# Other places for token splits, sums and weight parts ahead of the first Strassen units

**Trace summary.** How to read it: one execution, slowest core, us unless ns; L and a number is a source line. 1 busy time by engine, 2 the same in 40 slices (tenths; PEclk the granted TensorE clock), 3 DMA queues, 4 the chain that set the end, 5 groups by cost and what they waited for, 6 DMA issues and landing times. The chain is left out here.

```text
span 2902.6 us, 60300 instructions
## 1 busy us (share of the span) xinstructions
PE 2750.4 (95%) x24505; PEld 2498.9 (86%) x24505; DVE 1880.5 (65%) x3137; ACT 1121.2 (39%) x2276; POOL 1345.9 (46%) x997
## 2 busy tenths in 40 slices
PE   5999999989998999999999998888999999999997
PEld 4887866666667989999999997878998999999996
DVE  5342245578884786778765578887487777766555
ACT  4511026622224653343421235765464334432112
POOL 2411137733324634555535534775644456554521
PEclk8999999999999999999999999999999999999998
DMA  8546400077752423335447643101332244446742
GB/s 302 203 160 207 155 19 20 1 276 271 278 215 85 134 69 117 114 125 158 138 167 274 212 131 102 52 15 43 112 106 84 90 158 130 134 154 236 255 172 85
DMA packets 280781, 417.98 MB, mean 144 GB/s; under 512 B 16826, under 2 KB 200507, under 8 KB 272052
## 3 DMA queue, kind: packets, MB, share of 16 engines
q1 hardware_dynamic: 267564, 334.18, 34.8%
q0 software_dynamic: 11776, 75.50, 7.2%
q10 hardware_dynamic: 1168, 4.46, 0.4%
HBM read 318.76 MB, written 93.33 MB: 142 GB/s over the span
## 5 line engine op out<-in xcount | busy, mean ns | idle before, releaser
L944 PE MATMUL ps<-HS,w_split 128*128 128x272 f32 x1920 | 269.2, 290 | 2.7 <-ACT sg L1236 2.7
L944 PEld LDWEIGHTS ps<-HS,w_split 128*128 128x128 f32 x1920 | 250.6, 188 | 6.1 <-ACT sg L1236 5.9
L1584 POOL TENSOR_TENSOR w_split<-w_raw,w_split 128x512 fp32r<-128x512 f32 x120 | 169.4, 1424 | 171.5 <-ACT w_split L1228 171.5
L2674 PEld LDWEIGHTS ps<-HS_in,w_split 128*128 128x128 f32 x1728 | 222.1, 190 | 28.7 <-issue 18.0
L2674 PE MATMUL ps<-HS_in,w_split 128*128 128x272 f32 x1728 | 233.1, 293 | 8.5 <-DVE HS_in L2894 8.4
L919 PE MATMUL ps<-HS,w_ring 128*128 128x272 f32 x1296 | 170.6, 292 | 6.8 <-DVE HS L1954 3.8
L919 PEld LDWEIGHTS ps<-HS,w_ring 128*128 128x128 f32 x1296 | 166.5, 190 | 8.8 <-issue 6.1
L1584 POOL TENSOR_TENSOR hid<-w_raw,hid 128x512 fp32r<-128x512 f32 x80 | 110.1, 1396 | 113.9 <-ACT hid L1228 113.9
L962 PE MATMUL ps<-HS,w_ring 128*128 128x272 f32 x1152 | 158.6, 291 | 0.0
L962 PEld LDWEIGHTS ps<-HS,w_ring 128*128 128x128 f32 x1152 | 150.1, 190 | 0.6
L3935 PE MATMUL ps<-HS,w_ring 128*128 128x272 f32 x1008 | 133.3, 294 | 8.4 <-DVE Y L4458 4.5
(11 more groups left out here) (552 smaller groups left out, 6888.0 us busy)
## 6 DMA issues: line engine op xcount, KB each, us to landing
w_mod_half<-w_mod_in SPq DMA_DIRECT2D x40, 1024.0 KB, 6.3
part_spill<-Y_r SPq DMA_DIRECT2D x48, 544.0 KB, 5.2
HS<-part_spill SPq DMA_DIRECT2D x24, 1088.0 KB, 7.8
w_raw<-w_ffn_gate_in SPq DMA_DIRECT2D x44, 512.0 KB, 4.3
w_raw<-w_ffn_up_in SPq DMA_DIRECT2D x44, 512.0 KB, 4.7
w_raw<-w_ffn_down_in SPq DMA_DIRECT2D x44, 512.0 KB, 4.5
HS<-part_spill SPq DMA_DIRECT2D x24, 816.0 KB, 7.5
hid_spill<-hid SPq DMA_DIRECT2D x16, 1088.0 KB, 7.0
```

Source lines behind the costliest of these rows:

```text
L944: ins = pe.matmul(psum(U.banks(u)[b]), part_slot(j, a)[:, k, :], token_part(n, j, e)[:, k, :], start=(j < 3 and k == 0 and i == 0), stop=( ...
L1584: pool.tensor_tensor(part_slot(j, 1), part_from(j), part_slot(j, 0).bitcast(F32), ALU.subtract).then_inc(part_lo, 1)
L2674: ins = pe.matmul(bank(n), wt[:, a, k, :], HS[:, e, k, qs(q)], start=(k == 0 and j == 0), stop=(k == KD - 1 and j == 2))
```

**Starting point.**

- time, median of 3: 2902.69 us (2900.41 to 2904.57)
- the profiled execution: 2904.57 us, span 2902.6 us, mean granted clock 0.978
- busy: PE 2750.4 us (95%), DVE 1880.5 (65%), POOL 1345.9 (46%), ACT 1121.2 (39%)
- TensorE's Strassen products in unit 2 of layer 1 (L944): starts at 2206.09, 2207.60, 2209.11 us: 1.51 us apart
- first Strassen product: layer 0: 1054.54 us; layer 1: 2177.14 us

**Computes.**

```python
def swiglu(h, wg, wu, wd):
    return (jax.nn.silu(h @ wg) * (h @ wu)) @ wd

def trunk(x, c, pos, hist_a, hist_c, attend, chunk_rows, p):
    ...
        x = x + g_m * rmsnorm(y, p['norm_mix_post'][l])
        h = rmsnorm(x, p['norm_ffn_pre'][l]) * (1 + sc_f) + sh_f
        f = swiglu(h, p['w_ffn_gate'][l], p['w_ffn_up'][l], p['w_ffn_down'][l])
        x = x + g_f * rmsnorm(f, p['norm_ffn_post'][l])
```

**Modification.** In the lists of `stage_tail`:

- `token_low` for the first half of the tokens and products 1, 2 and 4 goes from VectorE to GpSimd, between `part_low(0, 2)` and `part_low(0, 3)`; product 6 stays on VectorE, ahead of unit 0. The semaphore `t_lo` is split in two.
- `sum_x(0, 3)` on TensorE goes one product earlier.
- VectorE does all four `token_sum` of the second half of the tokens before unit 0 (before: two of them), and `part_sum` 2, 4 and 1 ahead of `first_gate(0, 2)`. ScalarE's list is reordered with it.
- In all later batches ScalarE does `part_high(m + 1, 5)` and `(m + 1, 6)` at the end of the last unit of batch m instead of in the first unit of the next batch behind `copy_a`.

```diff
--- before.py
+++ after.py
@@ -362,7 +362,6 @@
 TOKEN_ROW = (0, 2, 1, 3, 4, 5, 6)
 SUM_ROW = (2, 0, 3, 1)
 FIRST_SLOT = (0, 1, 2, 5)
-TOKEN_LOWS = ((0, 1), (0, 2), (0, 4), (1, 2), (0, 6), (1, 1), (1, 4), (1, 6))
 
 
 def stage_tail(c, HS, l, w_out, spill, hid_spill, part_spill, nxt, out, ring, split, w_ahead):
@@ -413,9 +412,9 @@
         down_in = sems(nc, cm, "down_in0", "down_in1")
         hid_in = [sems(nc, cm, f"hid_in{k}_0", f"hid_in{k}_1") for k in range(NCHUNK + 1)]
         (w_hi, w_lo, computed, freed_act, y_squared, y_added, y_summed, x_late, x_scaled, h_made, h_hi, h_lo, t_made,
-         x_stored, t_hi, t_lo, first_freed, gated) = sems(
+         x_stored, t_hi, t_lo_pool, t_lo_dve, first_freed, gated) = sems(
             nc, cm, "w_hi", "w_lo", "computed", "freed_act", "y_squared", "y_added", "y_summed", "x_late", "x_scaled",
-            "h_made", "h_hi", "h_lo", "t_made", "x_stored", "t_hi", "t_lo", "first_freed", "gated")
+            "h_made", "h_hi", "h_lo", "t_made", "x_stored", "t_hi", "t_lo_pool", "t_lo_dve", "first_freed", "gated")
         y_root, y_inv, scaled, x_added, x_squared, x_acc, x_summed, x_root, x_inv, s_step = (
             sems(nc, cm, f"{name}_mix", f"{name}_ffn")
             for name in ("y_root", "y_inv", "scaled", "x_added", "x_squared", "x_acc", "x_summed", "x_root", "x_inv", "s_step"))
@@ -937,8 +936,12 @@
                 else:
                     pe.wait_ge(taken, 5 * u + j - 3)
                 pe.wait_ge(part_lo, NPROD * m + j + 1)
-                if u < 2 and j in (1, 2, 4, 6):
-                    pe.wait_ge(t_lo, TOKEN_LOWS.index((u, j)) + 1)
+                if u == 0 and j in (1, 2, 4):
+                    pe.wait_ge(t_lo_pool, {1: 1, 2: 2, 4: 3}[j])
+                elif u == 0 and j == 6:
+                    pe.wait_ge(t_lo_dve, 1)
+                elif u == 1 and j in (1, 2, 4, 6):
+                    pe.wait_ge(t_lo_dve, {1: 3, 2: 2, 4: 4, 6: 5}[j])
                 for k in range(KH):
                     for i, (a, e) in enumerate(((0, 0), (0, 1), (1, 0))):
                         ins = pe.matmul(psum(U.banks(u)[b]), part_slot(j, a)[:, k, :], token_part(n, j, e)[:, k, :],
@@ -1015,7 +1018,7 @@
                 for t in range(4):
                     if q == 0 and t == 2:
                         sum_y(3)
-                    if q == 2 and t == 0:
+                    if q == 1 and t == 3:
                         sum_x(0, 3)
                     product(U.first(t, q), KD + t, q)
             for u in range(END):
@@ -1211,9 +1214,10 @@
                 elif n == 0:
                     act.wait_ge(computed, U.first(1 if j == 2 else 2, 3) + 1)
                 elif j == 4:
-                    act.wait_ge(t_lo, TOKEN_LOWS.index((0, 4)) + 1)
+                    act.wait_ge(t_lo_pool, 3)
                 elif j == 6:
-                    act.wait_ge(t_lo, TOKEN_LOWS.index((0, 6)) + 1)
+                    act.wait_ge(t_lo_pool, 1)
+                    act.wait_ge(t_lo_dve, 1)
                 act.activation(token_part(n, j, 0), token_from(n, j), ACT.Copy).then_inc(t_hi, 1)
 
             def part_high(m, j):
@@ -1283,9 +1287,10 @@
 
                 if (u, spot) == (0, 0):
                     part_high(0, 5)
+                    token_high(1, 2)
                 if (u, spot) == (0, 1):
+                    token_high(1, 1)
                     part_high(0, 6)
-                    token_high(1, 1)
                 if (u, spot) == (0, 3):
                     token_high(1, 4)
                 if (u, spot) == (0, 4):
@@ -1311,9 +1316,6 @@
                 second = u - 3 if u >= 3 and mat and not n and U.UNIT[u - 3][1] in PAIRS else None
 
                 copy_a(u)
-                if u == U.FIRST[m] and m:
-                    part_high(m, 5)
-                    part_high(m, 6)
                 if second is not None:
                     sums_high(second, (0, 1, 2, 3))
                 first_beside(u, 0)
@@ -1339,6 +1341,9 @@
                 if late is not None:
                     sums_high(late, (2, 3))
                 finish(3)
+                if soon:
+                    part_high(m + 1, 5)
+                    part_high(m + 1, 6)
                 first_beside(u, 4)
 
             def input_high(q):
@@ -1410,28 +1415,28 @@
             root_x(0, 3)
             first_hidden(0, 1)
             first_sigmoid(1, 1)
-            for k in range(KD):
+            for k in range(4):
+                affine(3, k)
+            first_hidden(1, 1)
+            for k in range(4, KD):
                 affine(3, k)
             for r in range(2):
                 h_high(3, r)
-            first_hidden(1, 1)
-            first_sigmoid(0, 2)
             token_high(0, 1)
-            first_hidden(0, 2)
-            first_sigmoid(1, 2)
-            first_hidden(1, 2)
-            first_sigmoid(0, 3)
             part_high(0, 1)
             part_high(0, 2)
+            for f in range(2):
+                first_sigmoid(f, 2)
+                first_hidden(f, 2)
+            first_sigmoid(0, 3)
+            token_high(0, 2)
             first_hidden(0, 3)
-            token_high(0, 2)
             token_high(0, 4)
             first_sigmoid(1, 3)
+            token_high(0, 6)
+            first_hidden(1, 3)
             part_high(0, 3)
             part_high(0, 4)
-            first_hidden(1, 3)
-            token_high(0, 6)
-            token_high(1, 2)
 
             def down_high(t):
                 act.wait_ge(down_in[t % 2], 16 * (t // 2) + 16)
@@ -1584,6 +1589,11 @@
                 pool.tensor_tensor(part_slot(j, 1), part_from(j), part_slot(j, 0).bitcast(F32), ALU.subtract
                                    ).then_inc(part_lo, 1)
 
+            def token_low(j):
+                pool.wait_ge(t_hi, {1: 1, 2: 2, 4: 3}[j])
+                pool.tensor_tensor(token_part(0, j, 1), token_from(0, j), token_part(0, j, 0).bitcast(F32), ALU.subtract
+                                   ).then_inc(t_lo_pool, 1)
+
             def down_low(t):
                 w = slots[DOWN_SLOT[t]]
                 pool.wait_ge(down_hi, t + 1)
@@ -1638,7 +1648,13 @@
             early_lo(KD + 3)
             for i in range(2):
                 add_x(0, 3, i)
-            for j in range(NPROD):
+            part_low(0, 0)
+            part_low(0, 1)
+            part_low(0, 2)
+            token_low(1)
+            token_low(2)
+            token_low(4)
+            for j in range(3, NPROD):
                 part_low(0, j)
             def sums_low(u):
                 n = U.UNIT[u][3]
@@ -1776,9 +1792,9 @@
                                   ).then_inc(h_lo, 1)
 
             def token_low(n, j):
-                dve.wait_ge(t_hi, 4 + {2: 1, 1: 2, 4: 3, 6: 4}[j] if n else {1: 1, 2: 2, 4: 3, 6: 4}[j])
+                dve.wait_ge(t_hi, 4 + {2: 1, 1: 2, 4: 3, 6: 4}[j] if n else 4)
                 dve.tensor_tensor(token_part(n, j, 1), token_from(n, j), token_part(n, j, 0).bitcast(F32), ALU.subtract
-                                  ).then_inc(t_lo, 1)
+                                  ).then_inc(t_lo_dve, 1)
 
             def token_sum(n, j):
                 qa, qb = qs(2 * n), qs(2 * n + 1)
@@ -1897,16 +1913,11 @@
 
                 if (u, spot) == (0, 0):
                     token_low(1, 2)
-                if (u, spot) == (0, 1):
-                    token_low(0, 6)
-                    token_sum(1, 1)
                 if (u, spot) == (0, 2):
                     token_low(1, 1)
-                if (u, spot) == (0, 3):
-                    token_sum(1, 6)
                 if (u, spot) == (0, 4):
                     token_low(1, 4)
-                if (u, spot) == (1, 1):
+                if (u, spot) == (1, 0):
                     token_low(1, 6)
 
             def half(u):
@@ -1987,39 +1998,36 @@
             for j in (2, 4):
                 token_sum(0, j)
             first_up(0, 1)
+            first_low(0, 1)
             invert_x(0, 3)
-            first_low(0, 1)
             normal(3, 0)
             normal(3, 1)
             shift_samples()
             first_gate(1, 1)
+            token_sum(0, 1)
             first_up(1, 1)
-            token_sum(0, 1)
+            first_low(1, 1)
             h_low(3, 0)
             h_low(3, 1)
-            first_low(1, 1)
-            first_gate(0, 2)
-            first_up(0, 2)
             token_sum(0, 6)
-            first_low(0, 2)
             part_sum(0, 2)
             part_sum(0, 4)
-            first_gate(1, 2)
-            first_up(1, 2)
             part_sum(0, 1)
-            token_low(0, 1)
-            first_low(1, 2)
+            for f in range(2):
+                first_gate(f, 2)
+                first_up(f, 2)
+                first_low(f, 2)
+                token_sum(1, 2 + 2 * f)
             first_gate(0, 3)
+            token_sum(1, 1)
             first_up(0, 3)
-            token_sum(1, 2)
             first_low(0, 3)
-            token_low(0, 2)
             first_gate(1, 3)
+            token_sum(1, 6)
```

(3 more changed lines are left out.)

**Effect.** New time over old: 1.0108, so slower.

| | before | after |
|---|---|---|
| time, median | 2903.63 us (2900.41 to 2905.38) | 2933.49 us (2925.85 to 2936.15) |
| span of the profiled execution | 2902.6 us | 2932.7 us |
| mean granted clock | 0.978 | 0.974 |

The ratio is 1.0108, 95% interval 1.0094 to 1.0122: the kernel is 1.1% slower, about 30 us, where 8 us of gain were forecast.

A forecast was written before the change was run, and what follows sets the result against it. TensorE was taken to bound the kernel. Per layer -5.5 us in the first units plus 1.5 for the early sum gave -4.0, both layers -8: 2902.7 to 2894.5 us, 8 times in 10 between 2886 and 2903.

The forecast's parts named there:

- early sum: Last quarter's sum_x, one product earlier: its input is ready only at 2151.16, so TensorE waits some 1.5 us per layer.
- the first term: First Strassen units of each layer: moving token_low off VectorE and two token_sum earlier brings back 5.5 us per layer.
- the later units cancel out: Later units' ACT reordering: copy_a comes later but ahead of the fourth product, weight parts come sooner; no net change.
- The place of the loss: First Strassen units: TensorE's waits end on VectorE's additions, queued behind token preparation; about 8.1 us lost per layer.
- GpSimd's price: Each token_low moved to GpSimd takes about 2.76 us there and slows VectorE by about 1.1 us where they overlap.
- strongest counter-case: token_low delays weight parts, sigmoids and gates queue behind part_sum, copy_a is late everywhere: about 2907 us; slower given 0.06.
- 8.1 us: TensorE time estimated lost per layer at the first units: 17 products in 33.8 us where 25.7 are needed.

**Why the prediction was wrong.**

The forecast was 8 us faster, by 5.5 us won back per layer in the first Strassen units less 1.5 us for an early sum; measured were 30 us slower. (The sum itself has a slip: 2902.7 less 8 is 2894.7, not 2894.5 us.) The step that failed is the first term, 5.5 us per layer to be won, which weighed the operations that leave VectorE but not what the moved ones delay: the first units took 4.5 us per layer more. A second one failed too, that the later units cancel out: they took some 4 to 5 us per layer more. The main cause: three parts of the change, each taken alone, cost about a third of the loss each, because each puts work in front of something that TensorE waits for, in a list that is executed in order. Alone, the weight parts of the later batches gave a ratio of 1.0038, the three `token_low` on GpSimd 1.0033, and the new order of VectorE's and ScalarE's lists 1.0032; the early sum gave 1.0006, within its error. That sums to 1.0109, and the whole change measured 1.0108. How closely they add is partly luck, as each has an interval of about 0.1% on either side, and the parts do not simply add. Taking the three `token_low` back out of the whole change gave back 0.54%, half of the loss, and left 1.0054, where the other three parts alone sum to 1.0076.

**The place of the loss was read rightly, what could be won was not.** The first two units of a layer took 28.9 us where 14 products at 1.51 us need 21.1, and the waits did end on VectorE. From that it was taken that 5.5 us per layer would return. But VectorE and ScalarE wait for each other all through this stretch, so a place given to a token sum is taken from a gate, a sigmoid or a split that frees a PSUM bank or an operand. In the kernel after, TensorE's first Strassen product waited 2.3 us for a bank that `first_gate` frees, and the second 1.4 to 1.8 us for one of `first_up`; before, neither waited. After the change the two units took 33.4 us, and the stretch ahead of them 5.4 and 6.8 us more. No VectorE or ScalarE item was followed to the moment at which TensorE needs it; that step was missing.

**GpSimd's price was too low.** The prediction gave each offloaded `token_low` 1.1 us of hindrance to VectorE, read from a half-sized operation (a 1.28 us operation took 2.38 beside it). The hindrance was 2.0 us each. The full-sized ones run 2.5 to 2.7 us, and a VectorE operation that starts behind one waits for its end: the three token sums took 3.61, 3.25 and 3.07 us instead of 1.28, 6.1 us together, for 3.8 us taken off VectorE. The Trainium skill, in SBUF — State Buffer, section "Who interferes with whom", says that a VectorE instruction with two SBUF inputs contends with a GpSimd instruction that reads SBUF, that the contention is an exclusive lock, and that a VectorE instruction with at most one SBUF input, outside the modes that use two ports, does not contend. The trace of the kernel with the offload alone agrees in both halves: with GpSimd busy a gate of SBUF by PSUM took its usual 0.44 us, and a subtraction of two SBUF operands took 1.52 instead of 0.43. With the three back on VectorE the kernel went from 1.0108 to 1.0054.

**The queues were named and not priced.** The strongest counter-case in the prediction said that `token_low` would stand in front of the weight parts, that gates would queue behind the weight sums and that the copy would be late in every unit, and gave 2907 us with little chance. Those were the right mechanisms, at a seventh of their size: 4 us slower by that case, 30 measured. With `token_low` alone on GpSimd the second, third and fourth product waited 0.45, 0.93 and 1.95 us for GpSimd, and VectorE idled 6.10 us for weight part 3. In the whole change the fourth product waited 4.9 us in layer 0 and 3.65 in layer 1 for that part, but there GpSimd's queue was not what held it: GpSimd had stood idle 2.6 us, waiting for ScalarE's half of the split, which came behind the last `first_hidden`. With the new order of the lists alone that wait was already 3.13 us.

**The later units do not cancel out.** The prediction let `copy_a` come later, since its result is needed only by the fourth product. It gave the copy no time. But `copy_a` also waits for the last multiplication of the unit before, and so it had no slack left. Timeline of ScalarE, before and then after, at the start of a batch's first unit:

```profile
1257.74 0.43 ACT L1249 ACTIVATE Y<-sg 128x272 f32<-128x272 f32 x1 [2.72 <-DVE sg L1842]
1258.74 0.40 ACT L1236 ACTIVATE sg<-ps 128x272 f32<-128x272 f32 x1 [0.57 <-DVE Y L1856]
1259.03 1.14 ACT L1228 ACTIVATE hid<-w_raw 128x512 fp32r<-128x512 f32 x2
```

```profile
1268.72 0.43 ACT L1253 ACTIVATE Y<-sg 128x272 f32<-128x272 f32 x1 [2.73 <-DVE sg L1858]
1269.06 1.14 ACT L1232 ACTIVATE hid<-w_raw 128x512 fp32r<-128x512 f32 x2
1270.10 0.38 ACT L1240 ACTIVATE sg<-ps 128x272 f32<-128x272 f32 x1
```

From the last sigmoid to the copy it was 1.00 us (1257.74 to 1258.74) and is 1.38 us (1268.72 to 1270.10), since two weight parts, 1.14 us together, stand between. In the unit of the second fence the fourth product then starts 1.97 us behind the third, at 1270.53, where 1.51 us is the pace, and the fifth 1.61 us behind it; in the same unit before, both came 1.60 us behind. The waits for the copy are 0.35 us on average, thirteen times in layer 0, where before there were seven waits of together 2.7 us. The stretch from unit 2 to the `down` products grew by 5.3 and 5.7 us between the two traces and by about 3.7 us against four other kernels that there have the code of the kernel before, and this part alone made the kernel 0.38% slower. A small wait in a loop cost as much as the offload did alone, which was argued at length.

**The early sum was right in place and small in effect.** TensorE waited 1.33 and 1.44 us for it, as forecast (1.5). Alone it measured 1.0006 (0.9997 to 1.0016), and the first units took 0.8 us less per layer, which fits the norm behind the sum beginning earlier.

**A price that was not in the sum: the clock.** In the trace of the kernel before, TensorE's granted clock stayed at 1.00 through units 0 and 1 of both layers. After, it was 0.50 (1.2 of 2.4 GHz) in two stretches of layer 1's first unit; 12 matmuls then took 2.9 to 3.1 us instead of 1.7. Against 1.7 us each, the five slowed products of layer 1 (2.22, 3.09, 2.32, 3.06 and 2.92 us) come to 5.1 us more, and the two of layer 0 (3.06 and 2.22) to 1.9. That is an upper bound of what the clock cost, as behind the first and the third of the five TensorE waited for another engine anyway. Nor is it shown that only the longer waits bring the clock down. With the early sum alone, a product of layer 0 behind the same wait as before took 3.09 us, and the granted clock was 0.66 over 1072 to 1077. That product before, and then with the early sum alone:

```profile
1068.40 1.77 PE L944 MATMUL ps<-w_ring,hid 128*128 128x272 f32 x12 [2.05 <-DVE sg L1834]
```

```profile
1072.21 3.09 PE L944 MATMUL ps<-w_ring,hid 128*128 128x272 f32 x12 [2.05 <-DVE sg L1834]
```

What stays open is how the cost of the new order divides. With two places of ScalarE's list put back it went from 1.0032 to 1.0022, with overlapping intervals, and that run made a new wait by pairing VectorE's new order with a piece of ScalarE's old one. No run has the new order of one engine's list with the whole old order of the other's, so how much belongs to each is not known.

**What to carry to other kernels.**

Where engines execute fixed lists, price a moved operation by the next thing behind it that the bottleneck waits for, and take that thing's slack from all of its waits, not from the one that comes to mind; in a loop, a wait of a third of a microsecond is worth a look before a rare one of several. Before work of two SBUF operands goes to GpSimd, look at which VectorE operations will run beside it: with two SBUF operands, they can lose all of its remaining duration. And when a stretch is full of waits on an engine that is itself almost 90% busy, the sum of TensorE's waits is not what can be won; here 5.5 of 8.1 us were expected back and none came.

**What the runs showed of the hardware.**

- A VectorE operation with two SBUF inputs of 1088 columns took 3.07 to 3.61 us when it started behind a GpSimd subtraction of 2.5 to 2.7 us, and 1.28 us alone; one of 272 columns with a PSUM input took 0.44 us beside GpSimd as without it. GpSimd can be the one that waits: its subtraction of 1.29 us took 2.20 when it started just behind such a VectorE operation.
- The granted clock fell from 1.00 to 0.50 within a unit whose waits were 1.4 to 3.7 us long, and stayed at 1.00 in the trace of the kernel before, in units with waits of 0.4 to 2.1 us. With the early sum alone it was 0.66 over 5 us of a unit with waits of 0.5 to 2.1 us, so such waits are no safe ground either. In the kernel after it was back at 1.00 by 2220 us, when TensorE had worked without a break from 2213.
